# Modulation vectors leave TensorE in interleaved runs of 32 columns and are turned in 32x32 blocks on VectorE

## The diff under test

A vector's 1024 channels are no longer given to the four strips as quarters of 256 neighbours; strip g takes runs of 32 channels, every fourth run. A transpose of 32x32 blocks on VectorE (`dve.transpose`) then puts channel 128m+32g+j on partition 32g+j, straight from PSUM. ScalarE's copy, TensorE's selection product and its semaphores go away. For S1 and SC1 each piece is now computed in 16 matmuls of 128 columns that add up in PSUM in place of 4 of 512 columns, and the four TensorE sums, ScalarE's copies and some of the filler go away.

```diff
@@ vector_half (TensorE)
                     for k in (2 * c, 2 * c + 1):
+                        columns = ada_raw[:, c, k % 2 * D:(k % 2 + 1) * D].rearrange("p (m g j) -> p g m j", g=4, j=32)
                         for g in range(4):
-                            first = k % 2 * D + g * QUARTER
-                            mm = pe.matmul(b[32 * g:32 * g + 32, 0:QUARTER], cT[:, k, :],
-                                           ada_raw[:, c, first:first + QUARTER], start=k == 0, stop=k == DT - 1,
+                            mm = pe.matmul(b[32 * g:32 * g + 32, 0:QUARTER].rearrange("p (m j) -> p m j", j=32),
+                                           cT[:, k, :], columns[:, g], start=k == 0, stop=k == DT - 1,
                                            tile_position=(0, 32 * g))
-            def vector_turn(a):
-                pe.wait_ge(part_ready, a - 1)
-                ...
-                for h in range(HALVES):
-                    mm = pe.matmul(b[:, QUARTER + h * 4 * C:QUARTER + (h + 1) * 4 * C], part[:, h * P:(h + 1) * P],
-                                   pick[:].rearrange("p g c -> p (g c)"), start=True, stop=True)
-                mm.then_inc(mod_out, 1)
@@ slice_part_of (TensorE)
+                if q and h == 0:
+                    pe.wait_ge(slice_read, 2 * q + v - 1)
                 for k in range(DT // HALVES):
-                    mm = pe.matmul(bank[6 + v][32 * k:32 * k + 32, :], cT[:, h * (DT // HALVES) + k, :],
-                                   ada_raw[:, i % ADA_SLOTS, k * SLICE:(k + 1) * SLICE],
-                                   start=h == 0, stop=h == HALVES - 1, tile_position=(0, 32 * k))
+                    columns = ada_raw[:, i % ADA_SLOTS, k * SLICE:(k + 1) * SLICE].rearrange("p (m g j) -> p g m j", g=4, j=32)
+                    for g in range(4):
+                        mm = pe.matmul(bank[6 + v][32 * g:32 * g + 32, 0:P].rearrange("p (m j) -> p m j", j=32),
+                                       cT[:, h * (DT // HALVES) + k, :], columns[:, g],
+                                       start=h == 0 and k == 0, stop=h == HALVES - 1 and k == DT // HALVES - 1,
+                                       tile_position=(0, 32 * g))
                 mm.then_inc(ada_used, 1)
-            def slice_sum(q, v):
-                ...
-                for j in range(SLICE_TILES):
-                    mm = pe.matmul(bank[4 + v][:, 32 * j:32 * j + 32], wide_part[:, v, j * P:(j + 1) * P],
-                                   sum_w[:], start=True, stop=True)
@@ first_units (TensorE)
-                keep_busy(3, 6)
-                slice_part_of(0, 0, 0)
-                keep_busy(3, 6)
-                slice_part_of(0, 0, 1)
-                keep_busy(3, 6)
-                slice_part_of(0, 1, 0)
-                slice_sum(0, 0)
-                keep_busy(3, 4)
-                slice_part_of(0, 1, 1)
-                keep_busy(3, 2)
-                slice_sum(0, 1)
+                keep_busy(3, 3)
+                for v in range(2):
+                    for h in range(HALVES):
+                        slice_part_of(0, v, h)
+                        keep_busy(3, 5)
                 slice_part_of(1, 0, 0)
-                keep_busy(3, 5)
                 ready(pe, 1)
                 products(0, 0, 0)
                 slice_part_of(1, 0, 1)
                 products(0, 0, 1)
-                slice_sum(1, 0)
+                slice_part_of(1, 1, 0)
                 products(0, 0, 2)
-                slice_part_of(1, 1, 0)
+                slice_part_of(1, 1, 1)
                 products(0, 0, 3)
-                slice_part_of(1, 1, 1)
-                keep_busy(6, 3)
-                slice_sum(1, 1)
-                keep_busy(6, 8)
+                keep_busy(5, 3)
                 for k in range(SLICE_TILES, DT):
                     products(0, 0, k)
@@ (ScalarE: vector_copy and slice_copy go, with their calls)
-                act.activation(part[:], bank[6 + a % 2][:, 0:QUARTER], ACT.Copy).then_inc(part_ready, 1)
-                act.activation(wide_part[:, s % 2], bank[6 + s % 2][:], ACT.Copy).then_inc(slice_part, 1)
@@ finish_vector (VectorE)
-                dve.wait_ge(mod_out, a - 1)
-                ...
+                dve.wait_ge(ada_used, (a + 1) * CHUNKS)
+                dve.transpose(turned[:], bank[6 + a % 2][:, 0:QUARTER]).then_inc(vector_turned, 1)
+                dve.wait_ge(vector_turned, a - 1)
+                dve.tensor_tensor(mod[:, v], turned[:].rearrange("p (m c) -> p m c", c=32)[:, :, 0:C],
+                                  bias_mod(l)[:, v].unsqueeze(2).broadcast_to([P, DT, C]), ALU.add).then_inc(mod_read, 1)
@@ slice_input (VectorE)
-                    dve.wait_ge(slice_out, 2 * q + v + 1)
+                    dve.wait_ge(ada_used, HALVES * (2 * q + v + 1))
+                    own.then(dve.transpose(turned[:, 0:P], bank[6 + v][:, 0:P]))
```

More of the change, by code:

```diff
@@ L131, in trunk @@
         m_lo = sb("m_lo", [P, DT, T], F32R)
-        wide_part = z[:].rearrange("p m t -> p (m t)")[:, 0:2 * SLICE].rearrange("p (v c) -> p v c", v=2)
         with ExitStack() as c1:
@@ L169, in trunk @@
         rstd = sb("rstd", [P, T])
-        part = sb("part", [P, HALVES * P])
+        turned = sb("turned", [P, QUARTER])
         coef = sb("coef", [P, 2, DT, C])
@@ L176, in trunk @@
         cT = sb("cT", [P, DT, 32])
-        pick = sb("pick", [P, CHUNKS, C])
         ident = sb("ident", [P, P])
@@ L180, in trunk @@
         shift_w = sb("shift_w", [P, P])
-        sum_w = sb("sum_w", [P, 32])
         eps = sb("eps", [P, 1])
@@ L241, in trunk @@
         ada_used = sem("ada_used")
-        pick_ready = sem("pick_ready")
         hi_split = sem("hi_split")
@@ L250, in trunk @@
         part_ready = sem("part_ready")
-        mod_out = sem("mod_out")
-        slice_part = sem("slice_part")
-        slice_out = sem("slice_out")
+        vector_turned = sem("vector_turned")
         slice_read = sem("slice_read")
@@ L554, in vector_whole @@
                 vector_half(a, 1)
-            def vector_turn(a):
-                pe.wait_ge(part_ready, a - 1)
-                if a == 2:
-                    pe.wait_ge(pick_ready, 1)
-                b = bank[6 + a % 2]
-                for h in range(HALVES):
-                    mm = pe.matmul(b[:, QUARTER + h * 4 * C:QUARTER + (h + 1) * 4 * C], part[:, h * P:(h + 1) * P],
-                                   pick[:].rearrange("p g c -> p (g c)"), start=True, stop=True)
-                mm.then_inc(mod_out, 1)
             def beside(g):
@@ L572, in beside @@
                     vector_half(FIRST_HALF[g - 1], 1)
-                if g - 2 in FIRST_HALF:
-                    vector_turn(FIRST_HALF[g - 2])
             def prepare(l, b0, b1):
@@ L599, in slice_part_of @@
                 pe.wait_ge(ada_landed[i % ADA_SLOTS], (i // ADA_SLOTS + 1) * 16)
+                if q and h == 0:
+                    pe.wait_ge(slice_read, 2 * q + v - 1)
                 for k in range(DT // HALVES):
-                    mm = pe.matmul(bank[6 + v][32 * k:32 * k + 32, :], cT[:, h * (DT // HALVES) + k, :],
-                                   ada_raw[:, i % ADA_SLOTS, k * SLICE:(k + 1) * SLICE],
-                                   start=h == 0, stop=h == HALVES - 1, tile_position=(0, 32 * k))
-                mm.then_inc(ada_used, 1)
-            def slice_sum(q, v):
[L607 to L613, removed]
-                for j in range(SLICE_TILES):
-                    mm = pe.matmul(bank[4 + v][:, 32 * j:32 * j + 32], wide_part[:, v, j * P:(j + 1) * P],
-                                   sum_w[:], start=True, stop=True)
-                mm.then_inc(slice_out, 1)
+                    columns = ada_raw[:, i % ADA_SLOTS, k * SLICE:(k + 1) * SLICE].rearrange("p (m g j) -> p g m j", g=4, j=32)
[4 more added lines that the diff above has]
+                                       tile_position=(0, 32 * g))
+                mm.then_inc(ada_used, 1)
             def keep_busy(b, n):
@@ L643, in first_units, with up_phase @@
                 products(0, 0, 1)
-                slice_sum(1, 0)
+                slice_part_of(1, 1, 0)
                 products(0, 0, 2)
-                slice_part_of(1, 1, 0)
+                slice_part_of(1, 1, 1)
                 products(0, 0, 3)
-                slice_part_of(1, 1, 1)
-                keep_busy(6, 3)
-                slice_sum(1, 1)
-                keep_busy(6, 8)
+                keep_busy(5, 3)
                 for k in range(SLICE_TILES, DT):
                     products(0, 0, k)
-            def up_phase(l, f, vector):
+            def up_phase(l, f):
                 g0 = l * UNITS + UP[f]
@@ L668, in up_phase @@
                         products(l, f, k)
-                if vector is not None:
-                    vector_turn(vector)
                 for n in range(2, UP_UNITS):
@@ L843, in mixer @@
                     ready(pe, g0 + i)
-                    if i == 1:
-                        vector_turn(gap)
```

(32 more changed lines are left out.)

## The computation

```python
mod = (jax.nn.silu(c) @ w_ada + b_ada).reshape(B, N_MOD, D_MODEL)
s1, sc1, g1, s2, sc2, g2, s3, sc3, g3 = [mod[:, k] for k in range(N_MOD)]
h = modulate(x, s1, sc1)                       # x * (1 + scale) + shift
x = layer_norm(ALPHA * x + 0.5 * (1.0 + g1)[:, None] * swiglu(h, ffn1_wgu, ffn1_wdown), ln_g[0], ln_b[0])
h = modulate(x, s2, sc2)
...            # pooling and a gated linear recurrence side by side, then w_out
x = layer_norm(ALPHA * x + (1.0 + g2)[:, None] * mix, ln_g[1], ln_b[1])
h = modulate(x, s3, sc3)
x = layer_norm(ALPHA * x + 0.5 * (1.0 + g3)[:, None] * swiglu(h, ffn2_wgu, ffn2_wdown), ln_g[2], ln_b[2])
```

## Where the time went without the edit

| | |
|---|---|
| median time | 1016.41 us (1016.4 to 1016.82, 3 runs) |
| the profiled execution: time, span | 1016.85 us, 1014.7 us |
| TensorE matmul busy | 999.8 us, 99% |
| VectorE busy | 602.2 us, 59% |
| ScalarE busy | 458.2 us, 45% |
| mean DMA rate | 232 GB/s |
| TensorE waits named by the trace, whole span | 10.1 us, 8.3 of them for the first conditions |

### Profiler output for the unedited kernel

How to read it: one execution, slowest core, us unless ns; L and a number is a source line. 1 busy time by engine, 2 the same in 40 slices (tenths; PEclk the granted TensorE clock), 3 DMA queues, 4 the chain that set the end, 5 groups by cost and what they waited for, 6 DMA issues and landing times. The chain is left out here.

```text
span 1014.7 us, 19729 instructions
## 1 busy us (share of the span) xinstructions
PE 999.8 (99%) x8576; PEld 945.1 (93%) x8576; DVE 602.2 (59%) x908; ACT 458.2 (45%) x566; POOL 102.8 (10%) x160
## 2 busy tenths in 40 slices
PE   6999999999999999999999999999999999999997
PEld 4799999998988999999989999999998999999997
DVE  2356444556897755454567645455689866555563
ACT  3254443334685545343345434333468554444341
POOL 1060000000310430000005000000030034000000
PEclk9999999999999999999999999999999999999998
DMA  9998878876549797867677797858554867665631
GB/s 313 350 301 232 290 223 288 313 249 235 225 140 323 237 300 205 284 201 284 200 205 248 221 308 193 295 170 315 198 197 144 297 185 214 176 193 158 224 109 43
DMA packets 263159, 235.64 MB, mean 232 GB/s; under 512 B 7391, under 2 KB 240985, under 8 KB 263058
## 3 DMA queue, kind: packets, MB, share of 16 engines
q1 hardware_dynamic: 260960, 230.74, 72.0%
q0 software_dynamic: 2080, 3.58, 1.2%
q10 hardware_dynamic: 34, 0.07, 0.0%
HBM read 233.11 MB, written 1.78 MB: 231 GB/s over the span
## 5 line engine op out<-in xcount | busy, mean ns | idle before, releaser
L520 PE MATMUL bank<-m_hi,w_hi 128*128 128x264 f32 x1664 | 476.5, 286 | 0.4 <-DVE m_lo L1210 0.3
L521 PE MATMUL bank<-m_lo,w_hi 128*128 128x264 f32 x1664 | 471.9, 284 | 0.0
L522 PE MATMUL bank<-m_hi,w_lo 128*128 128x264 f32 x1664 | 471.3, 283 | 0.0
L1145 DVE TENSOR_TENSOR w_lo<-raw,w_hi 128x2048 fp32r<-128x2048 f32 (+3 forms) x154 | 334.0, 2169 | 211.6 <-ACT w_hi L898 210.8
L898 ACT ACTIVATE w_hi<-raw 128x2048 fp32r<-128x2048 f32 (+2 forms) x152 | 272.4, 1794 | 177.6 <-PE bank L522 159.2
L520 PEld LDWEIGHTS bank<-m_hi,w_hi 128*128 128x128 f32 x1664 | 313.4, 188 | 9.9 <-issue 8.0
L521 PEld LDWEIGHTS bank<-m_lo,w_hi 128*128 128x128 f32 x1664 | 313.6, 188 | 0.1
L522 PEld LDWEIGHTS bank<-m_hi,w_lo 128*128 128x128 f32 x1664 | 312.2, 188 | 0.0
L520 PE MATMUL bank<-h_hi,w_hi 128*128 128x264 f32 x672 | 193.6, 288 | 0.0
L522 PE MATMUL bank<-h_hi,w_lo 128*128 128x264 f32 x672 | 191.0, 284 | 0.0
L521 PE MATMUL bank<-h_lo,w_hi 128*128 128x264 f32 x672 | 190.7, 284 | 0.0
(11 more groups left out here) (233 smaller groups left out, 558.3 us busy)
## 6 DMA issues: line engine op xcount, KB each, us to landing
raw<-in_ffn_wgu_dram SPq DMA_DIRECT2D x168, 512.0 KB, 5.3
ada_raw<-in_w_ada_dram SPq DMA_DIRECT2D x72, 1024.0 KB, 9.3
raw<-in_ffn_wdown_dram SPq DMA_DIRECT2D x48, 512.0 KB, 3.6
raw<-in_ffn_wdown_dram SPq DMA_DIRECT2D x48, 384.0 KB, 4.4
raw<-in_w_in_dram SPq DMA_DIRECT2D x24, 512.0 KB, 4.6
raw<-in_w_out_dram SPq DMA_DIRECT2D x16, 384.0 KB, 6.1
raw<-in_w_out_dram SPq DMA_DIRECT2D x8, 256.0 KB, 7.0
x_rows<-in_x_prompt_dram SPq DMA_DIRECT2D x1, 1024.0 KB
```

The costliest lines, as they stand in the source:

```text
L520: pe.matmul(out, hi, r_hi, start=start, stop=False)
L521: pe.matmul(out, hi, r_lo, start=False, stop=False)
L522: mm = pe.matmul(out, lo, r_hi, start=False, stop=stop)
L1145: dve.tensor_tensor(w_lo[:, g % SLOTS, 0:n], raw[:, g % SLOTS, 0:n], w_hi[:, g % SLOTS, 0:n].bitcast(F32), ALU.subtract).then_inc(lo_split, 1)
```

## Forecast, written ahead of the run

TensorE, busy 99% of the span and never waiting after the opening, was taken to bound the kernel: 1016.4 - 7.2 (turns) - 6 (opening) = 1003.2 us. Predicted 1003.5 us, 8 in 10 between 999.5 and 1010.

## On the chip

Run time stayed within half a per cent, down by 0.34%.

The changed kernel takes 1012.72 us (median of 6 runs, 1012.31 to 1014.37) against 1016.38 us before (6 runs): a ratio of 0.9966, 95% interval 0.9955 to 0.9978. It is faster by 3.7 us, where 12.9 us were forecast. The profiled execution of it has a span of 1011.1 us, 3.6 us under the one before.

What follows compares the result with a forecast made beforehand.

Steps and rivals of the forecast that it cites:

- a microsecond could return as a wait for a unit: In the opening, weight loading is near its limit, so a microsecond of the saving could come back as a TensorE wait.
- The opening's own sum: Opening: last product not before 36.5 us, second half's first products near 40.5 us in place of 47.0; 6 us saved.
- The fear that 16 short matmuls cost more than 4 long ones: Opening: pieces become 16 short matmuls in place of 4 long ones and may be dearer, so 6 us was counted.
- The turns: Sixteen later vectors: TensorE's selection matmuls go, about 0.45 us a turn, 7.2 us in all.
- A second step: Turns moved to VectorE: its transposes run at 59% load, beside products, and should cost nothing.
- The rival, reads in runs: Vectors' matmuls: gaps make them 1.5 times as long, 60.4 to 90.6 us, kernel 1033 us; chance of slower 0.08.

## Looking back

### Why the prediction was right and wrong

Forecast: 1003.5 us, by 7.2 us from sixteen turns of a modulation vector taken off TensorE and 6 us from the opening. Measured: 1012.72 us. The direction was right, and each saving was there, but the whole of the opening's and part of the other were lost again.

**The main cause.** The opening did save 6 us: up to the last product ahead of weight unit 5 (counted from 0), TensorE was 6.1 us ahead of the kernel before. Eighteen steps into the unit it was 1.6 us behind. TensorE came to the unit before its data, since four loads of 1 MB for the third modulation vector stood ahead of it in a DMA queue that was already full. It stood idle for 5.56 us, the granted clock fell to half (1.00 to 0.50) in that time, and it lost another 1.95 us at that clock. With these 4 MB queued in halves behind units 5 and 8 in place of both behind unit 4, and nothing else altered, the changed kernel took 1006.3 us; the same move left the kernel before at 1017.11 us. With the opening's change alone the kernel was slower than before, 1018.16 us.

**The step that failed: "a microsecond could return as a wait for a unit."** The danger was named and mis-sized: it was put at a microsecond, which the sum of 1003.2 us doesn't even hold, and 7.7 us came back, all of the 6 us and more. The forecast had read a load's latency from the trace (8.7 us from issue to landing), and had used it only for the slices of the two vectors of the opening itself. It didn't ask when the next weight units land. The kernel before would have told: ScalarE took unit 5 up at 64.10 us after a wait of 0.74 us for its load, the split was done at 68.34 us, and TensorE came to it at 70.42 us. That is a slack of 2.1 us; with a lead of 6.1 us TensorE wants the unit at 64.3 us, about 4 us too early. A wait of 4.2 us was measured when GpSimd's small loads were released later, near their time in the kernel before.

**Why the wait was longer than that.** GpSimd's small loads of parameters and states are released by the split of unit 2. The faster opening released them at 46.3 us in place of 51.8 us, and while unit 5's data were still to come they took a quarter of the DMA engines' time (26.2% between 52 and 57 us) for 0.35 MB. With them held back until unit 3 was split, unit 5 was taken up at 64.54 us in place of 65.76 us and the wait fell from 5.56 to 4.2 us. The kernel took 1011.51 us, whose interval overlaps that of the changed kernel.

**The opening's own sum came out.** The last piece was forecast not before 36.5 us (by its terms, issue at 28.7 us and 8.7 us to land, it is 37.4 us) and ran at 37.23 us, right behind the first half's products and with no wait named; the second half's products were forecast at 40.5 us and began at 40.94 us. The fear that 16 short matmuls cost more than 4 long ones was nearly empty: a piece took 1.08 us against 1.06 us, apart from the first one, 1.94 us against 1.30 us.

**The turns: 7.2 us forecast, about 7.0 us removed, 5.1 us kept in the times.** A turn gave about 0.44 us (forecast 0.45), as the kernel's lead grows by that much with each. With the turns alone changed the kernel took 1011.65 us against 1016.71 us before. A second step, that the vector engine's transposes run at 59% load beside products and should cost nothing, failed in one place of each layer: beside the output projection VectorE works almost without a break (18.1 of 20 us before), the transpose of 0.45 us stands ahead of the split that TensorE wants next, and TensorE waits 0.74 us. Two such waits are 1.5 us. With the transpose moved ahead of the scan they fell to 0.27 us each; the time, 1012.47 us, doesn't show it beyond the noise. The Trainium skill, "VectorE: DVE Perf Modes", section "The three transpose paths", says that VectorE turns blocks of 32x32 only, which fits columns dealt out in runs of 32; no run here tries another form. In the trace, the transpose of 128x256 from PSUM took 0.44 us.

**The rival, reads in runs.** It didn't come about: the vectors' matmuls took 60.4 us, 381 ns each, in both kernels.

**A wait that the prediction left out.** It said that TensorE never waits after the opening. The kernel before has one such wait, 1.5 us for GpSimd's `z`; the changed kernel has it too, also 1.5 us, so it changes nothing in the difference.

Together: 6.1 + 16 x 0.44 - 7.67 - 2 x 0.74 = 4.0 us, against 3.7 us at the last tile and 3.7 us in the times. The 0.3 us that are left weren't looked into. With the third vector's load later the change was worth 1017.11 - 1006.3 = 10.8 us of the 12.9 forecast: the main loss was the wait and the half clock behind it, and the two waits at the output projections are 1.5 us of what is still missing.

### What to carry to other kernels

A time saved ahead of a full transfer queue can be lost again at the next tile. Here 6.1 us saved met a slack of 2.1 us. Before counting such a saving, find in the trace of before when each following tile was ready and when the engine on the critical path came to it; the difference is the slack, and what is saved beyond it comes back as a wait. A first reader that already waits for its load (0.74 us here) is the sign to look for. Then look at what stands ahead in the queue and isn't needed yet, and at what else is released by the same, now earlier, event.

An engine's mean load says nothing about the place where work is added to it: 59% over the span was 18.1 of 20 us just where the transpose stood ahead of a split.

### What the runs showed that was not expected

- Idle time on TensorE cost more than its length here: in 5.56 us without work the granted clock fell from 1.00 to 0.50, and the next 18 steps took 4.13 us in place of 2.18 us.
- A load asked for 5.5 us earlier was taken up 1.7 us later by its first reader (65.76 us in place of 64.10 us). The event that released it also released small loads on another queue; with these held back, 1.2 of the 1.7 us were gone.
- Matmuls that read columns in runs of 32 with gaps of 96, and 128-column matmuls in place of 512-column ones in four strips (32 instructions in place of 8 in the trace), cost TensorE next to nothing: 60.4 us for the vectors, as before, and 1.08 us a piece against 1.06 us; only the first piece took longer, 1.94 us against 1.30 us, which wasn't looked into.
